# Moving the low-part subtraction of 28 weight pieces from VectorE to GpSimd in a two-layer hybrid mixer and expert kernel

### What does this kernel compute?

```python
for l in range(2):
    h = rmsnorm(x, norm_mix_g[l])
    z = h @ w_in[l]
    z_dsa, z_rwkv, z_mlstm, z_fox, z_gate = split(z)
    y = dsa(z_dsa), rwkv7(z_rwkv), mlstm(z_mlstm), fox(z_fox)
    gates = split(sigmoid(z_gate))
    x = x + sum(gates[n] * (y[n] @ w_branch[l, n]) for n in range(4)) @ w_out[l]
    h = rmsnorm(x, norm_ffn_g[l])
    x = x + (swiglu(h, ...) if l == 0 else moe_swiglu(h, ...))   # dense, then 8 experts
return rmsnorm(x, final_norm_g)
```

### Which lines change?

In both layers, the low part of the second piece of every group but the first (`z_ml`) and the last (`out1`) is formed by GpSimd, 14 pieces a layer, with the same subtraction on the same operands. These low parts count on a semaphore of their own, and TensorE waits on the one that belongs to the piece. GpSimd walks through the schedule as the other engines do, so that these subtractions and the RWKV level masks stand in one queue in the schedule's order.

```diff
--- before.py
+++ after.py
@@ -209,6 +209,10 @@
         HIGH_SLOT += [n % HIGH_DENSE for n in range(DENSE_PIECES)]
 for _h in HIGH_SLOT:
     SPLIT_NO.append((SPLIT_NO[-1] if SPLIT_NO else 0) + (_h is not None))
+LOW_ON_POOL = {FIRST_OF[_l, _s] + 1 for _l in range(LAYERS) for _s in SPLIT_GROUPS[1:-1]}
+LOW_NO = []
+for _n, _h in enumerate(HIGH_SLOT):
+    LOW_NO.append(sum(HIGH_SLOT[_m] is not None and (_m in LOW_ON_POOL) == (_n in LOW_ON_POOL) for _m in range(_n + 1)))
 
 
 
@@ -629,7 +633,7 @@
             pe.wait_ge(piece_in(n), uses if e is None else e * (16 * EXP_PIECES // RING_OVER) + uses)
 
         def is_split(n):
-            pe.wait_ge(sem("split_lo"), SPLIT_NO[n])
+            pe.wait_ge(sem("split_lo_pool" if n in LOW_ON_POOL else "split_lo"), LOW_NO[n])
 
         def parts(o, lhs, rhs, first, last):
 
@@ -2281,7 +2285,8 @@
             for s in SCHEDULE:
                 if s[:3] == "lo:":
                     _, group_, kk = s.split(":")
-                    split_lo(FIRST_OF[l, group_] + int(kk))
+                    if FIRST_OF[l, group_] + int(kk) not in LOW_ON_POOL:
+                        split_lo(FIRST_OF[l, group_] + int(kk))
                 elif s == "out1" and l == 0:
                     split_lo(FIRST_DENSE)
                 step_vec(l, s)
@@ -2528,6 +2533,7 @@
     def _(gp):
         lt = LQ.rearrange("p h t n -> p (h t) n")[:, :, 0:P]
         lvl = c_("level").rearrange("p (a b) -> p a b", a=6)
+        levelled, lows = 0, []
         for l in range(LAYERS):
             if l == 0:
                 gp.wait_ge(sem("const_in"), 16)
@@ -2536,13 +2542,31 @@
                 gp.dma_start(small[:, :], small_in[l]).then_inc(sem(f"small{l}_in"), 16)
                 gp.dma_start(row[:, :], row_in[l:l + 1, :].broadcast_to([P, N_ROW])).then_inc(sem(f"row{l}_in"), 16)
 
-            gp.wait_ge(sem("rw_xt0"), l + 1)
-            for j in range(1, 6):
-                if j >= 3:
-                    full(gp, l, f"rZ{j - 2}_1")
-                for cs in CHUNKS:
-                    ins = nc.gpsimd.tensor_tensor(levd[j % 2][cs, :, :], lt[cs, :, cs], lvl[cs, j:j + 1, :].broadcast_to([64, 8, 64]), ALU.mult)
-                ins.then_inc(sem("rw_level"), 1)
+            for s in SCHEDULE:
+                levels = []
+                if s[:3] == "lo:":
+                    _, group_, kk = s.split(":")
+                    n = FIRST_OF[l, group_] + int(kk)
+                    if n in LOW_ON_POOL:
+                        gp.wait_ge(sem("split_hi"), SPLIT_NO[n])
+                        if levelled:
+                            gp.wait_ge(sem("rw_level"), levelled)
+                        lows.append(n)
+                        nc.gpsimd.tensor_tensor(low(n), raw(n), high(n).bitcast(F32), ALU.subtract).then_inc(sem("split_lo_pool"), 1)
+                elif s == "rw_x0":
+                    gp.wait_ge(sem("rw_xt0"), l + 1)
+                    levels = [1, 2]
+                elif s in ("rw_m1", "rw_m2", "rw_m3"):
+                    levels = [int(s[4]) + 2]
+                if levels:
+                    gp.wait_ge(sem("split_lo_pool"), max(LOW_NO[m] for m in lows))
+                for j in levels:
+                    levelled += 1
+                    if j >= 3:
+                        full(gp, l, f"rZ{j - 2}_1")
+                    for cs in CHUNKS:
+                        ins = nc.gpsimd.tensor_tensor(levd[j % 2][cs, :, :], lt[cs, :, cs], lvl[cs, j:j + 1, :].broadcast_to([64, 8, 64]), ALU.mult)
+                    ins.then_inc(sem("rw_level"), 1)
         full(gp, 1, "dY")
         gp.dma_start(gain_row, final_in[1:2, :].broadcast_to([P, D])).then_inc(sem("gain_in"), 16)
         gp.wait_ge(sem("gain_in"), 16)
```

### Where does the old version spend its time?

How to read it: one execution, slowest core, us unless ns; L and a number is a source line. 1 busy time by engine, 2 the same in 40 slices (tenths; PEclk the granted TensorE clock), 3 DMA queues, 4 the chain that set the end, 5 groups by cost and what they waited for, 6 DMA issues and landing times.

```text
span 1633.6 us, 34405 instructions
## 1 busy us (share of the span) xinstructions
PE 1562.8 (96%) x15502; PEld 1036.0 (63%) x15502; DVE 619.8 (38%) x1049; ACT 437.9 (27%) x672; POOL 37.7 (2%) x32
## 2 busy tenths in 40 slices
PE   6999999999999999999999999999989998899986
PEld 5987776899988987776765534554335543355422
DVE  4687866554644687866411110101001010010100
ACT  4565523444534564523300110001000010000110
POOL 0000030000000000030100000000000000000000
PEclk9999999999999999999999999999999999999999
DMA  7443313454654443313999999999999999999995
GB/s 286 158 152 129 129 54 114 151 201 170 242 202 160 160 151 129 129 66 142 428 400 387 405 429 427 425 425 427 427 426 425 425 428 427 426 426 425 427 426 219
DMA packets 41394, 473.25 MB, mean 290 GB/s; under 512 B 4576, under 2 KB 4576, under 8 KB 5792
## 3 DMA queue, kind: packets, MB, share of 16 engines
q1 hardware_dynamic: 40736, 468.86, 71.0%
q0 software_dynamic: 512, 2.17, 0.4%
HBM read 469.97 MB, written 1.05 MB: 288 GB/s over the span
## 4 chain that ended last, share of the span: by engine, by line
PE 75%; DMA 12%; DVE 9%; ACT 3%; issue 1%; SPq 0%; DVEq 0%; ACTq 0%
PE bank L621 65%; DMA pairs_high<-stream 11%; DVE ring_a_r L1858 2%; DVE arena L1858 2%; PE bank L1057 1%; ACT high_a L1499 1%; PE bank L1291 1%; DVE arena L1864 1%; DVE arena L2048 1%; DMA smalls<-small 1%; ACT arena L1558 1%; DVE arena L2045 1%; PE bank L1049 1%; DVE xn L1858 1%; PE bank L701 0%
## 5 line engine op out<-in xcount | busy, mean ns | idle before, releaser
L621 PE MATMUL bank<-pairs_high,hsel 128*32 128x256 f32 (+1 forms) x4320 | 333.2, 408 | 9.5 <-DMA pairs_high<-stream 8.8
L621 PEld LDWEIGHTS bank<-pairs_high,hsel 128*32 128x32 f32 (+1 forms) x4320 | 162.2, 114 | 168.3 <-issue 74.9
L1858 DVE TENSOR_TENSOR ring_a_r<-ring_a,high_a 128x2048 fp32r<-128x2048 f32 x82 | 188.6, 2305 | 122.3 <-ACT high_a L1499 122.1
L1858 DVE TENSOR_TENSOR arena<-arena,bank 128x256 f32<-128x256 f32 (+2 forms) x122 | 44.5, 392 | 446.5 <-ACT arena L1772 433.7
L1499 ACT ACTIVATE high_a<-ring_a 128x2048 fp32r<-128x2048 f32 x82 | 157.2, 1917 | 120.5 <-PE bank L621 97.5
L621 PE MATMUL bank<-pairs_high,actT 128*32 128x256 f32 (+1 forms) x2048 | 165.5, 413 | 9.6 <-DMA pairs_high<-stream 9.6
L621 PE MATMUL bank<-hT_h,ring_a_r 128*128 128x256 f32 x592 | 167.5, 283 | 0.0
L621 PE MATMUL bank<-pairs_low,hsel 128*32 128x256 f32 (+1 forms) x1952 | 161.3, 415 | 5.1 <-DMA pairs_low<-stream 5.1
L621 PE MATMUL bank<-high_a,hT_h 128*128 128x512 f32 x384 | 155.0, 404 | 3.2 <-DVE ring_a_r L1858 2.2
L1772 ACT ACTIVATE arena<-bank 128x256 f32<-128x256 f32 (+1 forms) x84 | 26.2, 347 | 478.5 <-PE bank L621 478.5
L621 PE MATMUL bank<-high_a,hT_l 128*128 128x512 f32 x384 | 149.9, 390 | 0.0
(11 more groups left out here) (345 smaller groups left out, 1698.8 us busy)
## 6 DMA issues: line engine op xcount, KB each, us to landing
pairs_high<-stream SPq DMA_DIRECT2D x113, 2048.0 KB, 32.3
pairs_low<-stream SPq DMA_DIRECT2D x54, 2048.0 KB, 32.0
ring_a<-stream SPq DMA_DIRECT2D x107, 1024.0 KB, 4.8
pairs_low<-stream SPq DMA_DIRECT2D x2, 1024.0 KB, 36.3
consts<-const SPq DMA_DIRECT2D x1, 1079.0 KB, 7.1
resid<-x SPq DMA_DIRECT2D x1, 1024.0 KB, 4.9
smalls<-final_g POOLq DMA_DIRECT2D x2, 512.0 KB, 8.7
y<-xn SPq DMA_DIRECT2D x2, 512.0 KB, 4.0
```

The lines of the kernel that those rows point to most:

```text
L621: ins = mm(o, lhsT, rhs, start=start, stop=stop)
L1858: return v.tensor_tensor(o, i0, i1, op)
```

### How long did it take before?

| | |
|---|---|
| median of three executions | 1635.75 us (1633.89 to 1636.36) |
| profiled execution | 1635.48 us, span 1633.6 us |
| TensorE busy | 1562.8 us (96%) |
| VectorE busy | 619.8 us (38%) |
| ScalarE busy | 437.9 us (27%) |
| GpSimd busy | 37.7 us (2%) |
| granted TensorE clock | 0.996 |
| low parts on VectorE with `high_a` (L1858) | 82 of 2305 ns, 188.6 us |

### What happened to the run time?

The kernel after takes 1650.57 us (median; 1650.4 to 1652.74) against 1636.05 us, a ratio of 1.01 with a 95% interval of 1.0087 to 1.0112: 14.5 us slower, about 1%. 1642.5 us was forecast, 7 us slower; the measured time is at the upper end of the stated range, 1633 to 1651 us.

The account below looks back on a forecast made before the run. TensorE was taken to set the pace in the mixers, busy 96% of the span. Waits of 13 us less 6 us given back by VectorE made 7 us slower: 1642.5 us, between 1633 and 1651 us.

Parts of the forecast that it names:

- TensorE waits where one projection group follows another: At z_lat, z_mvo, z_fox about 1.5 us a group, at out0 about 2 us: 6.5 us a layer, 13 us in all.
- The price of GpSimd's subtraction: Each moved 128x2048 subtraction: an estimated 5.1 us on GpSimd, 2.8 us more than on VectorE.
- VectorE gives back 6 us: Top-k stretch and before the RWKV products: moved subtractions on the chain give back about 3 us a layer, 6 us in all.
- TensorE's projections fill VectorE's stretches: Top-k stretch and before the RWKV products: gate projections fill these; L621 matmuls waited 3.2 us in all for low parts.
- The strongest way to the other side: VectorE's chain is right, filler only hides delay: three subtractions a layer, 14 us, leave the path; about 1627 us; faster 0.15.

### Why was the prediction wrong, and where it was right?

The prediction had two terms: TensorE waiting for GpSimd's longer subtraction, 13 us, less a relief of VectorE, 6 us, which made 7 us. Measured were 14.5 us (1636.05 to 1650.57 us). The first term was right, and the second was not there. The runs below were measured beside a kernel before of 1635.12 us, and each loss is taken against the kernel before beside it.

- **That TensorE waits where one projection group follows another: right, and the main cause.** With the low parts of z_lat, z_mvo, z_fox (three early groups that follow one another) and out0 (the first output group) formed by VectorE again, and the other ten groups of a layer left on GpSimd, the kernel took 1638.2 us: the loss fell from 14.5 to 3.1 us, so 11.4 us came back. In these groups the high part of the second piece can start only when the group before is finished, and TensorE has 5.5 us of work on the first piece. High and low part together were 4.2 us (1.9 + 2.3), and became 6.5 us (1.9 + 4.6) and the steps between. The chain of waits shows it, TensorE from 49.94 us directly behind GpSimd's 45.30 to 49.89. Counted in the trace, the three early groups and out0 lose 1.5, 1.3, 1.2 and 1.6 us, 11.2 us in two layers.
- **The price of GpSimd's subtraction: nearly right.** It was estimated at 5.1 us, four times a 512-column operation of 1.28 us; it takes 4.6 us. The Trainium skill, in "GPSIMD Engine Reference", section "Performance versus the Vector engine", gives 4497 ns on GpSimd and 2293 ns on VectorE for an addition of 2048 columns; the trace agrees, with 4618 and 2300 ns. That 1.5 us a group came out is in part luck: the price was 0.5 us too high, and with 4.6 us the same sum gives 1.0 us a group, less than the 1.2 to 1.5 us that were lost; what makes up the rest is not shown.
- **That VectorE gives back 6 us: wrong, and this is the step that failed.** Where the ten groups that have other work between stay on GpSimd, the kernel is 3.1 us slower than before the change (1638.2 against 1635.12 us), not 6 us faster. I reckoned the moved subtractions as time that VectorE gets back, 2.3 us each, and left out that the two engines can hold each other. In these traces an operation of VectorE that takes two tensors from SBUF, or a scalar operation from SBUF to SBUF, stands until the subtraction that GpSimd has begun is over. At z_rw1 an instruction of 0.28 us lasts 4.45 us, at gate01 one of 0.50 us lasts 4.72 us (two groups with mixer work around them). For 2.3 us less work VectorE stands 4.2 us. VectorE's busy time fell by 34 us instead of 64. With the low parts of z_lat, z_mvo, z_fox and out0 on VectorE, the chain loses 2.3 us a layer at z_rw1, up to gate01's first low part, and 0.6 us from there to the first branch product, and gains 0.6 us after it: 4.5 us lost in two layers by the trace, 3.1 us by the medians. The 0.6 us gained are all the relief that the chain shows, 1.2 us in two layers.
- **The hold is shown by itself.** With all low parts on VectorE as before, and four spare subtractions of 3.6 us on GpSimd whose result nobody uses, the kernel took 1649.23 us, 14.1 us more. The Trainium skill states the rule in "SBUF — State Buffer", section "Who interferes with whom": a VectorE instruction with two SBUF inputs contends with a GpSimd instruction that reads SBUF, and the one that comes second blocks fully. These traces agree, in both directions: GpSimd's spare subtraction lasted 5.60 instead of 3.60 us where VectorE's subtraction had started 0.14 us earlier, and seven operations of VectorE with two inputs took 6.89 instead of 3.62 us where GpSimd had started first.
- **That TensorE's projections fill VectorE's stretches: wrong for a delay, right for a gain.** The spare subtractions held VectorE for about 3.3 us at each of four places, and nearly all of it came out as time (14.1 us). But after the first branch product, where three subtractions a layer had moved, the chain ran through TensorE where it had run through VectorE and became only 0.6 us shorter.
- **Why single holds can't be priced by adding.** With z_rw1 and gate01 back on VectorE, and the other twelve groups on GpSimd, the kernel took 1645.24 us: the loss fell by 4.4 us, where I had counted 8 us in the trace. Once gate01's hold is gone, VectorE meets GpSimd's subtraction for the next group, gate10, and stands there: two operations that take 0.43 us together last 3.22 us. From gate01's first low part to the first branch product it is 26.84 us whether the hold is at gate01 or at gate10, and 26.25 us with both subtractions on VectorE. So what came back is z_rw1's share.
- **What is left with all six groups back: nothing.** With z_lat, z_mvo, z_fox, out0, z_rw1 and gate01 on VectorE and the other eight pieces a layer on GpSimd the kernel took 1636.23 us, a ratio of 1.0008 (0.9998 to 1.0018). The hold at gate10 is still in it and cancels the relief of 0.6 us; no run here tells how much a relief of VectorE without any hold would bring.
- The strongest way to the other side was that VectorE is the path, and that its relief would outweigh TensorE's waits and give 1627 us. That VectorE is the path at these places was right, as the spare subtractions show; it failed by the same step, the hold.

### What carries over to other kernels?

Before work moves from VectorE to GpSimd, ask which VectorE instructions will run beside it: in these traces those with two SBUF inputs, and scalar operations from SBUF to SBUF, wait until the GpSimd instruction ends (0.28 us became 4.45 us), so the move may cost more time on VectorE (4.2 us here) than it takes off (2.3 us). And where a buffer is freed late and the next operand is made in a relay, read the slack of that relay from the trace (1.3 us here) and compare it with how much longer the new engine takes (2.3 us), group by group; groups with other work between can bear it, those without cannot.

### What did the runs show of the hardware?

- GpSimd's 128x2048 subtraction in float32 takes 4.6 us with two different inputs and 3.6 us with one tensor as both inputs; VectorE's takes 2.3 us.
- Beside a running GpSimd subtraction, VectorE's `TENSOR_SCALAR` and `SCALAR_TENSOR_TENSOR` from SBUF went from 0.28 and 0.50 us to 4.45 and 4.72 us, up to GpSimd's end; MAX8 and MATCH_REPLACE8 on one SBUF tensor kept 0.62 us (for two) and 0.41 us. `SCALAR_TENSOR_TENSOR` with one input in PSUM kept 0.29 and 0.42 us beside GpSimd's subtraction at 102.43 us, and `RECIPROCAL` of 128x512 kept 3.35 us beside the one at 190.37 us.
